# Aligned inner activations in two feed-forwards, and block-diagonal compressed keys, in a two-layer kernel on one core

**Trace summary.** The page is one execution under the profiler, slowest core; times in us unless marked ns, Lnnn a source line. Parts: engine busy times, 40 slices in busy tenths (PEclk is TensorE's granted clock), DMA queues, the critical chain, the costliest instruction groups (busy, mean ns, idle before and its releaser), DMA issues.

```text
span 765.8 us, 9107 instructions
## 1 busy us (share of the span) xinstructions
PE 718.2 (94%) x3503; PEld 581.9 (76%) x3503; DVE 502.5 (66%) x746; ACT 375.1 (49%) x609; POOL 89.8 (12%) x119
## 2 busy tenths in 40 slices
PE   3899999999989999999999978998889999999996
PEld 3787887777867888888978757796667888888885
DVE  5765656656488787786668585766678755534634
ACT  4654546456745445344445435454535555633531
POOL 2541000200131100000000020001102212100000
PEclk9999999999999999999999999999999999999999
DMA  9868622233327697685767658463344965355411
GB/s 324 289 220 297 209 96 70 99 110 110 111 94 276 238 326 273 234 317 172 269 238 253 225 139 297 167 218 117 111 164 147 343 224 202 132 216 188 154 43 56
DMA packets 78715, 148.71 MB, mean 194 GB/s; under 512 B 3284, under 2 KB 13824, under 8 KB 78544
## 3 DMA queue, kind: packets, MB, share of 16 engines
q1 hardware_dynamic: 76464, 142.85, 53.4%
q0 software_dynamic: 1776, 4.58, 2.2%
q10 hardware_dynamic: 432, 0.70, 0.3%
HBM read 147.07 MB, written 1.05 MB: 193 GB/s over the span
## 4 chain that ended last, share of the span: by engine, by line
PE 75%; DVE 12%; ACT 6%; issue 4%; POOL 2%; DMA 1%; SPq 0%; DVEq 0%; ACTq 0%; POOLq 0%
PE bank L470 21%; PE bank L472 21%; PE bank L471 21%; DVE weights_low L1700 5%; PE bank L493 4%; ACT weights_high L1074 3%; PE bank L655 1%; DMA raw_weights<-in_w_in 1%; PE bank L690 1%; PE bank L764 1%; DVE uT_low L1721 1%; POOL stat L2480 1%; PE bank L657 1%; POOL merge_gates L2534 1%; PE bank L708 1%
## 5 line engine op out<-in xcount | busy, mean ns | idle before, releaser
L1700 DVE TENSOR_TENSOR weights_low<-raw_weights,weights_high 128x1024 fp32r<-128x1024 f32 (+4 forms) x222 | 259.0, 1182 | 167.0 <-ACT weights_high L1074 163.9
L1074 ACT ACTIVATE weights_high<-raw_weights 128x1024 fp32r<-128x1024 f32 (+4 forms) x222 | 224.4, 1021 | 148.6 <-PE bank L472 143.4
L470 PE MATMUL bank<-weights_high,uT_high 128*128 128x512 f32 (+4 forms) x672 | 268.1, 399 | 12.7 <-DVE weights_low L1700 6.6
L472 PE MATMUL bank<-weights_low,uT_high 128*128 128x512 f32 (+4 forms) x672 | 256.1, 381 | 0.0
L471 PE MATMUL bank<-weights_high,uT_low 128*128 128x512 f32 (+4 forms) x672 | 255.3, 380 | 0.0
L470 PEld LDWEIGHTS bank<-weights_high,uT_high 128*128 128x128 f32 x672 | 127.5, 190 | 39.6 <-DVE weights_low L1700 10.6
L472 PEld LDWEIGHTS bank<-weights_low,uT_high 128*128 128x128 f32 x672 | 127.3, 189 | 24.0
L471 PEld LDWEIGHTS bank<-weights_high,uT_low 128*128 128x128 f32 x672 | 127.6, 190 | 21.7 <-issue 2.2
L470 PE MATMUL bank<-weights_high,hidden_high 128*128 128x512 f32 x216 | 86.0, 398 | 0.4 <-DVE weights_low L1700 0.4
L472 PE MATMUL bank<-weights_low,hidden_high 128*128 128x512 f32 x216 | 86.0, 398 | 0.0
L471 PE MATMUL bank<-weights_high,hidden_low 128*128 128x512 f32 x216 | 85.2, 395 | 0.0
(11 more groups left out here) (256 smaller groups left out, 587.3 us busy)
## 6 DMA issues: line engine op xcount, KB each, us to landing
raw_weights<-in_w_ff SPq DMA_DIRECT2D x32, 1024.0 KB, 5.3
raw_weights<-in_w_in SPq DMA_DIRECT2D x24, 1024.0 KB, 6.3
raw_weights<-in_w_ada SPq DMA_DIRECT2D x24, 1024.0 KB, 7.4
raw_weights<-in_w_gate SPq DMA_DIRECT2D x10, 1024.0 KB, 5.5
raw_weights<-in_w_up SPq DMA_DIRECT2D x10, 1024.0 KB, 5.4
raw_weights<-in_w_down SPq DMA_DIRECT2D x10, 1024.0 KB, 5.8
raw_weights<-in_w_out SPq DMA_DIRECT2D x8, 1024.0 KB, 5.1
raw_weights<-in_w_in SPq DMA_DIRECT2D x4, 528.0 KB, 6.0
```

What stands on the lines that cost most here:

```text
L470: te.matmul(dst, xh, wh, start=u["opens"] and j == 0, stop=False)
L472: last = te.matmul(dst, xh, wl, start=False, stop=u["closes"] and j == u["kn"] - 1)
L1074: sc.activation(high[:, at, 0:u["kn"] * u["n"]].rearrange("p (k n) -> p k n", k=u["kn"]), W.view(u["slab"])[:, u["at"]:u["at"] + u["kn"], ...
L1700: v.tensor_tensor(l, W.view(u["slab"])[:, u["at"]:u["at"] + u["kn"], :], h.bitcast(F32), ALU.subtract).then_inc(unit_low, 1)
```

**Starting point.**

| | us |
|---|---|
| median of three runs | 768.65 (768.43 to 768.8) |
| profiled execution, whole | 767.21 |
| profiled execution, span of the core | 765.8 |
| PE busy in the span | 718.2 (94%) |
| DVE, ACT, POOL busy | 502.5, 375.1, 89.8 |

**Task.**

```
# first layer, compressed attention (8 query heads, 2 key groups g of 4 heads h, head width 64, 15 compressed keys c)
sc = jnp.einsum('bqghd,bcgd->bqghc', qb, kc).astype(jnp.float32) * scale
pc = jax.nn.softmax(jnp.where(cm, sc, NEG_INF), axis=-1) * cm

# first layer, feed-forward (inner width 2816)
return (jax.nn.silu(u @ w_gate) * (u @ w_up)) @ w_down

# second layer, feed-forward (inner width 4096)
a = jnp.square(jax.nn.relu(jnp.einsum('bsd,df->bsf', h, w_ff1[l])))
x = x + gt2[:, None, :] * jnp.einsum('bsf,fd->bsd', a, w_ff2[l])
```

**Patch.**

1. A tile of 152 float32 (608 bytes) that nothing uses is placed ahead of `hidden_high` and one ahead of `hidden2_high`. The four tiles begin 608 bytes later, at 142336 and 175104, which are multiples of 128 (and of 1024).
2. `kcd` becomes `[P, G, NC]`: a block-diagonal tile. POOL clears it ahead of `cmp_probs`; ACT waits for `cmp_zero` and copies the two groups' keys in two instructions instead of one.
3. `cmp_scores(q)` makes four products of 128 rows and 30 columns (both groups at once) instead of eight of 64 rows and 15 columns, and the wait `heads_apart` is gone.
4. DVE's first addition (L1918) reads the bank in the new order.

```
@@ tiles
-        kcd = mb("cmp_kT", [P, NC])
+        kcd = mb("cmp_kT", [P, G, NC])
...
+        sb("hidden_offset", [P, HID_OFFSET], stack=hidden_stack)
         hid_h = sb("hidden_high", [P, KF2, T], F32R, stack=hidden_stack)
         hid_l = sb("hidden_low", [P, KF2, T], F32R, stack=hidden_stack)
...
+        sb("hidden2_offset", [P, HID_OFFSET], stack=hid2)
         hid2_h = sb("hidden2_high", [P, KF2, T], F32R, stack=hid2)
         hid2_l = sb("hidden2_low", [P, KF2, T], F32R, stack=hid2)
@@ PE, cmp_scores(q)
-                for h in range(NSA_H):
-                    rows = slice((h // HPG) * DH, (h // HPG + 1) * DH)
-                    if h == HPG:
-                        last.then_inc(heads_apart, 1)
-                        pe.wait_ge(heads_apart, q + 1)
-                    last = te.matmul(bank.ap[:, h * 16:h * 16 + NC], nqT[rows, h % HPG, tile(q)], kcd[rows, :],
-                                     start=True, stop=True)
+                for j in range(HPG):
+                    last = te.matmul(bank.ap[:, j * CPAD:j * CPAD + G * NC], nqT[:, j, tile(q)],
+                                     kcd[:, :, :].rearrange("p g c -> p (g c)"), start=True, stop=True)
@@ ACT, in the product dv
-            sc.activation(kcd[:, :], fills["cmp_kv"].ap[:, 0:NC], ACT.Copy).then_inc(keys_copied, 1)
+            act.wait_ge(cmp_zero, 1)
+            for g in range(G):
+                rows = slice(g * DH, (g + 1) * DH)
+                last = sc.activation(kcd[rows, g, :], fills["cmp_kv"].ap[rows, 0:NC], ACT.Copy)
+            last.then_inc(keys_copied, 1)
@@ DVE, cmp_shift(q)
-                sc = f.ap[:, 0:NSA_H * 16].rearrange("p (h c) -> p h c", h=NSA_H)[:, :, 0:NC]
-                v.tensor_tensor(p_, sc, each(cmp_add[:, q, :]), ALU.add).then_inc(f.emptied, 1)
+                sc = f.ap[:, 0:HPG * CPAD].rearrange("p (j c) -> p j c", j=HPG)[:, :, 0:G * NC]
+                sc = sc.rearrange("p j (g c) -> p g j c", g=G)
+                added = cmp_add[:, q, :].unsqueeze(1).unsqueeze(1).to_broadcast([P, G, HPG, NC])
+                v.tensor_tensor(p_.rearrange("p (g j) c -> p g j c", g=G), sc, added, ALU.add).then_inc(f.emptied, 1)
@@ POOL
             gp_.memset(vbd[:, :, :, :], 0.0)
+            gp_.memset(kcd[:, :, :], 0.0)
             gp_.memset(pc[:, :, :, :], 0.0).then_inc(cmp_zero, 1)
```

More of the change, by code:

```diff
@@ L17 @@
 UNIT = 1024
+HID_OFFSET = 152
 SPLIT_UNITS = 4
@@ L369, in build @@
         steps, values_done = sem("product_steps_done"), sem("values_done")
-        heads_apart = sem("cmp_scores_first_half_done")
         unit_high, input_high, scalar_own = sem("unit_high_done"), sem("input_high_done"), sem("scalar_own")
```

**Effect.** The kernel now needs 0.52% less time.

The changed kernel takes 765.08 us in the median against 768.64 us for the kernel before: 0.9948 of it, with a 95% interval of 0.9935 to 0.996. That is faster, and inside the forecast range of 760.5 to 766.6, but the gain is 3.6 us where the sum had 6.3. The profiled execution took 764.68 us, its span 763.4. In what follows L472, L473 and L474 are the products that were L470, L471 and L472 before, L495 the transposes (L493), L706 the compressed scores (L708), L688 and L1300 the products from `projected` and ACT's copies of `probsT` (L686, L1298), L1072 and L1702 the weight copy and subtraction (L1074, L1700), L1287 the exponential of the compressed scores (L1285), L1899 DVE's maxima (L1897).

The account below looks back on a forecast made before the run. PE, busy 94% of the span with 75% of the chain, was taken as the bound. -4.1 - 2.3 + 0.1 = -6.3 on the profiled 767.21 gave 760.9, as a median 762.4 us; range 760.5 to 766.6.

Parts of the forecast that it names:

- part two: Compressed scores in the item loop: 0.95 us per block instead of 2.11, saving 2.3 us, less 0.1 for the clear.
- one more slow stretch: Anywhere PE is the bound: a further fall to the 1.2 GHz level, up to 2.0 us, widening the range to 766.1.
- rival (a): Second products with `hidden`: the tile's start is not the reason, 608 bytes change nothing; 766.4 us, chance 0.12.
- part one: Second feed-forward products: an aligned start of `hidden` takes a group of three from 0.700 to 0.680 us, saving 4.1 us.
- the `uT` row: Undisturbed products from the aligned `uT` tile: 0.680 us per group, taken as nearest row for what aligned `hidden` would reach.
- Rival (b): Second products: stationary rows and weight slots at the same multiples collide, 20 ns per group slower; 770.7 us, chance 0.04.
- all three engines move forward, and I count 2.3 us: Around both compressed scores: PE, DVE and ACT all start earlier, so PE's whole 2.3 us saving counts.
- rival (c): Item loop: DVE and ACT swallow the scores' gain, leaving 4.1 less 0.1 and half of 2.3; 763.5 us, chance 0.06.
- the copy of 111.01 us: ACT's weight copy behind the second scores: some 2.2 us earlier if all gain shows; 1.2 or less means swallowed.
- the stretch of the earlier trace rows: Behind the second scores, 107.70 to 111.10 us: granted clock 0.50, costing 2.0 us; might vanish, not in the sum.
- The small prices: POOL's clear of `kcd` +0.1 us; ACT's second key copy at most 0.18, hidden; DVE's addition unchanged at 0.28.
- Or a fall may come at another place: Wherever PE is the bound: a clock fall elsewhere than behind the second scores, at +2.0 us, not in the sum.

Follow-up runs that it names:

- part one alone: The kernel before with only the 608 unused bytes ahead of both pairs of hidden tiles, scores as before; 764.49 us, 0.9929.
- before again: The kernel before, unchanged, run and profiled once more; 769.59 us, 1.0.
- part two alone: The kernel before with only the block-diagonal compressed scores, hidden tiles where they were; 769.27 us, 1.0.

**Why the prediction was right or wrong.**

The time of 765.08 us lies in the range, but 2.7 us above the forecast of 762.4, and nearly all of that is part two, which was to bring 2.3 - 0.1 us and brought nothing that can be measured. The range holds it because its upper end had been stretched for half of part two and one more slow stretch (766.1), and then to the middle of rival (a) (766.6). So the range says nothing for the mechanism of part two; part one alone is borne out.

**Part one** came as forecast, in place and in size: `down` and `ff2` shrink by 63.62 - 62.06 and 90.25 - 87.78, together 4.0 us where the step had 4.1, and the distance goes to the `uT` row, which was the step's choice between its ends. Rival (a) falls: the same start further back gives 0.700, the two tiles swap their distances when they swap their starts. Rival (b) falls: rows at the multiples of the weights' rows do no harm.

Starts that are all multiples of 16 bytes differ: 0.680 us aligned, 0.686 at 64 past, 0.700 at 32, 0.707 at 16. The Trainium skill (SBUF — State Buffer, Specifications) gives SBUF lines of 16 bytes, with a price for each step to a new one. By that alone every one of these starts but the one at 4 would be as good as an aligned one; the runs here disagree, and the measurement decides.

**Part two: the saving on PE was near, the sentence "all three engines move forward, and I count 2.3 us" was wrong.** PE's saving was even larger than forecast: 2 x (2.11 - 0.81) = 2.6 us, since 0.95 was too much for a block. The bound that applied was the one that the step itself named, half of it, and the reason was the one of rival (c): DVE's and ACT's row between the scores. At the first score DVE gains not "some 1.2 us" but about the 0.58 us for which it had stood there; its addition starts 2.22 us behind the score before and 1.65 in the changed kernel, where it comes straight behind work of its own:

```profile
102.03 0.35 DVE L1909 SCALAR_TENSOR_TENSOR rows_c_d<-rows_c_d,score_scales 128x128 f32<-128x128 f32 x1
102.30 0.28 DVE L1922 TENSOR_TENSOR cmp_probs<-bank,constants 128x120 f32<-128x120 f32 x1
```

What the step missed was the order in ACT's queue. It took the copy of 111.01 us as the mark of success, and that copy's wait of 1.56 us for PE as the argument against (c). Both were read in a profile with the low clock of the earlier trace rows just ahead of them. In the second profile of before, where the clock doesn't fall there, the same copy waits 0.27 us, and the exponential stands ahead of the copies as it does after the change:

```profile
110.23 0.30 ACT L1285 ACTIVATE cmp_probs<-cmp_probs 128x120 f32<-128x120 f32 x1 [1.00 <-DVE cmp_probs L1921]
110.44 1.04 ACT L1074 ACTIVATE weights_high<-raw_weights 128x1024 fp32r<-128x1024 f32 x1
111.76 1.06 ACT L1074 ACTIVATE weights_high<-raw_weights 128x1024 fp32r<-128x1024 f32 x1 [0.27 <-PE bank L472]
```

The copy came some 8.5 us behind the first score, against 11.4 in the profile of the earlier trace rows: by more than the 2.2 us asked for. Against the 9.9 of the undisturbed profile it is only some 1.4 us, close to the 1.2 that was to speak for (c). And PE's next long stand is not for that copy: the chain goes on over the maxima and `probsT`, and the exponential ahead of the copies holds these up.

The bookkeeping, from the first compressed score to L688 and from there to the end of A: 15.82 + 20.09 us in the undisturbed profile of before, 14.54 + 21.80 in the changed kernel, 13.10 + 20.15 with the exponential moved. So of the 2.7 us up to L688 (15.82 - 13.10) 1.44 go at the stand, and 1.7 more (21.80 - 20.09) in the stretch at 0.50 right behind it. Rival (c) had the first of these and so 763.5 for the whole; the second makes it nothing.

**The clock.** The prediction named the stretch of the earlier trace rows, gave it 2.0 us, and put it into no sum. The 2.0 was too much; its "10 matmuls instead of 22" sets products of 512 columns against a stretch in which 16 of the 22 are score matmuls. It costs 1.5: with the old scores A is 35.9 in three profiles without a fall near 108 us (before again, part one alone, the same start further back) and 37.4 to 37.6 in four with one. So the fall comes and goes with the execution, and was no fixed feature of the kernel before. With the new scores it was never seen at that place, as the prediction thought possible. Instead there is one behind the stand, in all four profiles with the new scores, the old order on ACT and an unmoved `uT`. "Or a fall may come at another place" was the sentence; it belonged into the sum with a price and a place, behind the longest stand that the change makes.

**The small prices.** The clear costs POOL 0.06 us from start to start, not 0.11, and PE's transposes behind the rotation stand for 0.33 us in part two alone, against 0.37 before and 0.34 before, again: nothing to be seen. ACT's second key copy and DVE's addition (0.28 us, as before) were hidden or equal, as forecast. One sum is slightly off: for rival (b) to decide, 3.7 us (17 ns a group) are enough, and 18 ns a group are 3.9; nothing hangs on it. POOL's timeline of the changed kernel:

```profile
39.84 0.13 POOL L2528 MEMSET cmp_kT<- 128x30 f32 x1
39.90 0.53 POOL L2529 MEMSET cmp_probs<- 128x512 f32 x1
```

**What stays open.** Why the remainder costs, and why 64 past costs less than the other starts off a multiple of 128, no run shows. That the stand brings the fall about is only argued: four profiles have a stand of 1.7 us and a fall right behind it, the two with the exponential moved have neither, but the one with `uT` moved has the stand without a fall.

**What to carry to other kernels.**

Look at where the tile from which the stationary operand is loaded begins in a partition; two tiles of one shape with different distances between their matmuls are the sign, and a spare tile ahead of one is a cheap trial. PE time saved in a loop with a fixed order is worth only as much as the next thing PE waits for moves forward: follow the chain from the saving to that instruction, and look in its engine's queue for one that waits ahead of it. Compare profiles stage by stage, since starts and stretches at a lower clock differ between executions of one kernel by more than such a change is worth; and take a wait as evidence only when a profile without the low clock shows it too.

**What the runs showed of the hardware.**

The distance of three products of 128 x 512 by how far past a multiple of 128 bytes the stationary tile begins:

| bytes past | 0 | 4 | 16 | 32 | 64 | 96 |
|---|---|---|---|---|---|---|
| us for three | 0.680 | 0.700 | 0.707 | 0.700 | 0.686 | 0.700 |

All 14 profiles have a fall of the granted clock to 0.50 between 441 and 455 us and one in the last 4.3 us of the span. Other falls come in one execution of a kernel and not in the next: near 27 us, near 108, near 478 and near 536. The one at 477.1 us makes the piece from `down` to `ff2` of the changed kernel 1.35 us longer than in its third profile, the one near 108 makes A of the kernel before 1.5 us longer. Two such falls more or less are as much as the second part of this change was meant to bring.
